# Attention's norm roots behind its projection, x transposed by quarters, early head splits, and a weight-stationary FFN up-projection

**Trace summary.** The page is one execution under the profiler, slowest core; times in us unless marked ns, Lnnn a source line. Parts: engine busy times, 40 slices in busy tenths (PEclk is TensorE's granted clock), DMA queues, the critical chain, the costliest instruction groups (busy, mean ns, idle before and its releaser), DMA issues.

```text
span 3016.1 us, 41519 instructions
## 1 busy us (share of the span) xinstructions
PE 2944.0 (98%) x14681; PEld 2473.6 (82%) x14681; DVE 1828.8 (61%) x2315; ACT 1374.8 (46%) x1898; POOL 111.5 (4%) x114
## 2 busy tenths in 40 slices
PE   7999999999999999999999999999999999999999
PEld 4678887788888889988888799997788888878877
DVE  6878878788774345554445667665544544544464
ACT  6732222433343244434444577674544444434353
POOL 0000000010110000001110000000000000000000
PEclk9999999999999999999999999999999999999999
DMA  7855545444554225543334545555455555555554
GB/s 282 298 187 189 182 180 188 147 167 160 190 187 168 91 99 188 185 137 110 111 112 147 168 152 156 158 157 174 157 185 181 187 182 186 182 191 187 188 177 161
DMA packets 144277, 515.12 MB, mean 171 GB/s; under 512 B 16240, under 2 KB 16288, under 8 KB 142256
## 3 DMA queue, kind: packets, MB, share of 16 engines
q1 hardware_dynamic: 141264, 495.01, 48.9%
q0 software_dynamic: 2912, 18.74, 1.6%
HBM read 511.55 MB, written 2.13 MB: 170 GB/s over the span
## 4 chain that ended last, share of the span: by engine, by line
PE 57%; ACT 2%; issue 2%; DVE 2%; DMA 0%; ACTq 0%; DVEq 0%
PE main L1609 48%; PE main L1602 6%; PE aux L1570 1%; ACT w_hi L584 1%; PE aux L1744 0%; PE aux L1735 0%; DVE w_lo L1005 0%; DMA hankel<-bias_by_distance 0%; PE main L1958 0%; ACT L808 0%; PE aux L1795 0%; PE main L1682 0%; DVE h_lo L1127 0%; DMA bias_by_distance<-ext 0%; DVE act_lo L1109 0%
## 5 line engine op out<-in xcount | busy, mean ns | idle before, releaser
L1005 DVE TENSOR_TENSOR w_lo<-raw,w_hi 128x1024 fp32r<-128x1024 f32 x836 | 1038.9, 1246 | 872.7 <-ACT w_hi L584 862.5
L584 ACT ACTIVATE w_hi<-raw 128x1024 fp32r<-128x1024 f32 x836 | 880.3, 1058 | 1297.9 <-PE main L1609 971.2
L1609 PE MATMUL main<-w_hi,h_hi 128*128 128x512 f32 (+1 forms) x1472 | 561.8, 382 | 6.0 <-DVE h_lo L1269 3.1
L1609 PE MATMUL main<-w_hi,h_lo 128*128 128x512 f32 (+1 forms) x1472 | 552.6, 375 | 0.0
L1609 PE MATMUL main<-w_lo,h_hi 128*128 128x512 f32 (+1 forms) x1472 | 552.3, 375 | 0.0
L1609 PE MATMUL main<-w_hi,act_hi 128*128 128x512 f32 (+1 forms) x1408 | 535.7, 380 | 2.9 <-DVE sT L1183 1.5
L1609 PE MATMUL main<-w_hi,act_lo 128*128 128x512 f32 (+1 forms) x1408 | 528.3, 375 | 0.0
L1609 PE MATMUL main<-w_lo,act_hi 128*128 128x512 f32 (+1 forms) x1408 | 527.8, 375 | 0.0
L1602 PE MATMUL main<-act_hi,w_hi 128*128 128x256 f32 (+1 forms) x960 | 322.6, 336 | 3.7 <-DVE act_lo L1109 2.9
L1602 PE MATMUL main<-act_hi,w_lo 128*128 128x256 f32 (+1 forms) x960 | 320.9, 334 | 0.0
L1602 PE MATMUL main<-act_lo,w_hi 128*128 128x256 f32 (+1 forms) x960 | 319.9, 333 | 0.0
(11 more groups left out here) (270 smaller groups left out, 2487.9 us busy)
## 6 DMA issues: line engine op xcount, KB each, us to landing
raw<-in_w_ffn_up SPq DMA_DIRECT2D x176, 512.0 KB, 3.3
gates<-in_w_side SPq DMA_DIRECT2D x128, 512.0 KB, 3.3
raw<-in_w_in_ret SPq DMA_DIRECT2D x128, 512.0 KB, 4.0
raw<-in_w_in_conv SPq DMA_DIRECT2D x120, 512.0 KB, 4.1
raw<-in_w_out SPq DMA_DIRECT2D x96, 512.0 KB, 3.4
raw<-in_w_ffn_down SPq DMA_DIRECT2D x88, 512.0 KB, 3.3
raw<-in_w_mod SPq DMA_DIRECT2D x64, 512.0 KB, 4.5
raw<-in_w_sb SPq DMA_DIRECT2D x64, 384.0 KB, 3.1
```

The source lines that it names most:

```text
L584: A(w_hi[:, slot, :], raw[:, slot, :], ACT.Copy).then_inc(hi_split, 1)
L1005: V.tensor_tensor(out=w_lo[:, slot, :], in0=raw[:, slot, :], in1=w_hi[:, slot, :].bitcast(F32), op=ALU.subtract).then_inc(lo_split, 1)
L1609: ins = mm(bank[:, c0:c1], x, w_part[:, slot, j * n + c0:j * n + c1], start=(k == 0 and j == 0 and i == 0), stop=(k == per - 1 and j == 1 ...
```

**Old kernel.**

| what | value |
|---|---|
| the profiled execution's own time | 3017.88 us |
| span of its trace | 3016.1 us |
| granted TensorE clock, mean | 0.995 |
| TensorE matmul busy | 2944.0 us, 98% |
| TensorE weight load busy (overlaps the matmuls) | 2473.6 us, 82% |
| VectorE busy | 1828.8 us, 61% |
| ScalarE busy | 1374.8 us, 46% |
| DMA, mean over the span | 171 GB/s |

**Computes.**

```python
x = rms_norm(x_after_two_layers, final_norm_w)
h = rms_norm(x, ln_mix_pre)
q_sb, k_sb, v_sb, q_dl, k_dl, v_dl = split(h @ w_in)       # 8 + 8 heads of 128
o = concat(stick_breaking_attention(q_sb, k_sb, v_sb),
           dilated_mixture(q_dl, k_dl, v_dl, rel_bias))     # a bias for each distance, from rel_bias
o = rms_norm(o, ln_head)                                    # per head
x = x + rms_norm(o @ w_out, ln_mix_post)
h = rms_norm(x, ln_ffn_pre)
g, u = split(h @ w_gate_up)                                 # 5632 columns each
x = x + rms_norm((silu(g) * u) @ w_down, ln_ffn_post)
x = x + sigmoid(rms_norm(x, ln_pli) @ w_pli_gate) * (p @ w_pli_proj)
```

**Patch.** The final norm and attention's first norm are no longer applied to x before the projection. `mix_group` takes x a quarter (512 columns) at a time in the epilogues of layer 1's output projection: the quarter is multiplied by the final norm's row for a sum of squares, and the quarter of x itself is transposed, scaled by both norms' columns (`mix_a`) and split into `mix_hi` and `mix_lo`. The product of both inverse roots is applied when a head's projection is read from PSUM. x itself is normalized later (`final_x`), between the steps of the sb heads. The bias is written to DRAM once for each partition and read back mirrored by one DMA during layer 1's last stages, so the flip product is gone. The heads are split in pairs during dil (`early_heads`), and only the last in the head of out2, whose order of steps changes and whose constant products go. The FFN's first projection keeps the weights stationary and moves 256 tokens, so its result comes out transposed; its inverse roots become a row that is broadcast by a product. The first chunk of a stage that follows a paired stage no longer waits for the last chunk's banks.

```diff
         def last_head(front, back, split, k):
-            todo = {0: ["f0", "s0", "f1", "s1"], 1: ["f2", "s2"], 2: ["f3", "s3"], 3: ["f4", "s4"], 4: ["f5", "f6", "s5"],
-                    5: ["f7", "b3", "s6"], 6: ["b4", "b5"], 7: ["b7", "s7"]}[k]
+            todo = {0: ["f0"], 1: ["f1", "s6"], 2: ["f2", "f3"], 3: ["f4"], 4: ["f5", "f6"], 5: ["f7", "b3", "b4", "b5"],
+                    6: ["b7", "s7"], 7: []}[k]
...
-            pool.wait_ge(s["x_grp"], 4)
+            pool.wait_ge(s["bT3"], 1)
+            pool.dma_start(scratch, ext[:].unsqueeze(1).to_broadcast([HEADS, P, 384])).then_inc(s["bT4"], 16)
+            pool.wait_ge(s["bT4"], 16)
+            pool.wait_ge(s["rt_y"], 17)
+            pool.dma_start(bias[:], bass.AP(tensor=scratch.tensor, offset=P - 1, ap=[[383, P], [384 * P, HEADS], [1, 256]])).then_inc(s["bT5"], 16)
...
+            def mix_group(kg, k):
+
+                if k == 2:
+                    act.wait_ge(s["x_grp"], kg + 1)
+                    for t in range(2):
+                        ins = A(dtmp[:], xf[t][:], ACT.Square, accum_out=ssq_fin[:, t, kg:kg + 1])
+                        if t == 0:
+                            ch.link(ins)
+                    ins.then_inc(s["fin_sq"], 1)
+                if k == 4:
+                    act.wait_ge(s["xT_ready"], 5 + kg)
+                    for kk in range(4):
+                        kt = 4 * kg + kk
+                        bank, c0 = norm_bank(2, kg, kk)
+                        ins = A(mix_hi[:, kt * 256:(kt + 1) * 256], bank[:, c0:c0 + 256], ACT.Copy, scale=mix_a[:, kt:kt + 1])
+                    ins.then_inc(s["h_hi_ready"], 1)
...
+            def early_heads(j):
+
+                act.wait_ge(s["a_y"], 2 * j + 3)
+                A(o_hi[:, ds(512 * j, 512)], X[:, ds(2 * D + 512 * j, 512)], ACT.Copy).then_inc(s["p_hi_ready"], 1)
...
             def ffn_up(e, par, k):
                 if k == 0:
-                    act.wait_ge(eaten, chunk_end("ffn_up", e))
-                    act.wait_ge(s["norm_rstd"], 6)
-                    act.wait_ge(s["f_T"], e + 1)
-                    for t in range(2):
-                        ins = A(fs[:, t, :], main[2 * par + t][:, 0:256], ACT.Silu, scale=scale_h[:, t:t + 1])
-                    ins.then_inc(free_a, 1)
+                    act.wait_ge(s["f_g"], e + 1)
+                    A(fs, fs, ACT.Silu).then_inc(s["f_s"], 1)
                 if k == 2:
-                    act.wait_ge(s["f_T"], e + 2)
+                    act.wait_ge(s["f_p"], e + 1)
                     pause()
-                    A(f_hi[:, ds(e * 512, 512)], aux[0][:, :], ACT.Copy).then_inc(s["f_hi"], 1)
+                    A(f_hi[:, ds(e * 512, 512)], ff, ACT.Copy).then_inc(s["f_hi"], 1)
...
+            def mix_group(kg, k):
+
+                if k == 1:
+                    if kg == 0:
+                        dve.wait_ge(s["gate_row"], 16)
+                    else:
+                        dve.wait_ge(s["fin_sq"], kg)
+                    cs = slice(kg * 512, (kg + 1) * 512)
+                    for t in range(2):
+                        ins = V.tensor_tensor(out=xf[t][:], in0=x3[:, t, cs], in1=gates[:, 1, cs], op=ALU.mult)
+                    ins.then_inc(s["x_grp"], 1)
+                if k == 5:
+                    norm_step(3, 2, None, mix_hi, mix_lo, lambda b, kt: mix_a[:, kt:kt + 1], None, kg)
+
+            def early_heads(j):
+
+                dve.wait_ge(s["p_hi_ready"], 17 + j)
+                V.tensor_tensor(out=o_lo[:, ds(512 * j, 512)], in0=X[:, ds(2 * D + 512 * j, 512)], in1=o_hi[:, ds(512 * j, 512)].bitcast(F32),
+                                op=ALU.subtract).then_inc(s["p_lo_ready"], 1)
 
...
 
             def ffn_up(e, par, k):
+                blocks = lambda ap: ap.rearrange("p (b n) -> p b n", b=2)
+                inv = inv_row[:].unsqueeze(1).to_broadcast([P, 2, 256])
                 if k == 0:
-                    dve.wait_ge(free_a, done_a["ffn_up"] + e + 1)
-                    for t in range(2):
-                        ins = V.scalar_tensor_tensor(out=ff[:, t, :], in0=main[2 * par + t][:, 256:512], scalar=scale_h[:, t:t + 1], in1=fs[:, t, :], op0=ALU.mult, op1=ALU.mult)
-                    ins.then_inc(free_d, 1)
+                    dve.wait_ge(eaten, chunk_end("ffn_up", e))
+                    V.tensor_tensor(out=blocks(fs), in0=blocks(main[2 * par][:, :]), in1=inv, op=ALU.mult).then_inc(s["f_g"], 1)
+                    V.tensor_tensor(out=blocks(ff), in0=blocks(main[2 * par + 1][:, :]), in1=inv, op=ALU.mult).then_inc(free_d, 1)
+                if k == 1:
+                    dve.wait_ge(free_d, done_d["ffn_up"] + e + 1)
+                    dve.wait_ge(s["f_s"], e + 1)
+                    V.tensor_tensor(out=ff, in0=ff, in1=fs, op=ALU.mult).then_inc(s["f_p"], 1)
                 if k == 2:
                     dve.wait_ge(s["f_hi"], e + 1)
                     sl = ds(e * 512, 512)
-                    V.tensor_tensor(out=f_lo[:, sl], in0=aux[0][:, :], in1=f_hi[:, sl].bitcast(F32), op=ALU.subtract).then_inc(s["f_lo"], 1)
+                    V.tensor_tensor(out=f_lo[:, sl], in0=ff, in1=f_hi[:, sl].bitcast(F32), op=ALU.subtract).then_inc(s["f_lo"], 1)
                     dve.wait_ge(s["f_lo"], e + 2)
+
+            def up_start(k):
+                prepare(5, ln("ffnpre"), residual, k)
+                if k == 6:
+                    for t in range(2):
+                        ins = V.tensor_scalar(out=diag[t], in0=mat("ident"), scalar1=scale_h[:, t:t + 1], scalar2=None, op0=ALU.mult)
+                    ins.then_inc(s["inv_d"], 1)
+                if k == 7:
+                    dve.wait_ge(s["inv_T"], 1)
+                    V.tensor_copy(out=inv_row[:], in_=aux[0][:, 0:256]).then_inc(s["inv_in"], 1)
+                    dve.wait_ge(s["inv_in"], 1)
...
 
                 phase(f"in{L}_ret", ret_start, lambda e, par, k: ret(L, e, k))
+                def out_step(L, e, par, k):
+                    out_layer(L, e, par, k)
+                    if L == 1:
+                        mix_group(e, k)
+                        if (e, k) == (0, 4):
+                            dve.wait_ge(s["bT2"], 1)
+                            V.tensor_tensor(out=ext[:], in0=aux[3][0:HEADS, 0:384], in1=dadd[:], op=ALU.add).then_inc(s["bT3"], 1)
+
                 phase(f"out{L}", lambda k: run_out_head(L, k, lambda j: ret(L, 7, j), lambda j: branch(j, L), lambda: side_end(SIDE_CHUNKS - 1),
                                                         gate_turn),
-                      lambda e, par, k: out_layer(L, e, par, k))
-                out_layer(L, 3, 1, 0)
...
             def sb_start(k):
-                prepare(3, ln("mixpre"), final_norm, k)
-                if k == 1:
-
-                    dve.wait_ge(s["bT2"], 1)
-                    V.tensor_tensor(out=ext[:], in0=aux[0][0:HEADS, 0:384], in1=dadd[:], op=ALU.add).then_inc(s["bT3"], 1)
+                if k == 0:
+                    out_layer(1, 3, 1, 0)
+                mix_group(3, k)
+                if k == 5:
+                    dve.wait_ge(s["out_sq"], 8)
+                    norm_sum(2, 2, rstd)
+                    dve.wait_ge(s["fin_sq"], 4)
+                    ch.link(V.tensor_reduce(out=sum_fin[:], in_=ssq_fin[:], axis=AX.X, op=ALU.add))
+                    ch.link(V.tensor_tensor(out=sum_fin[:], in0=sum_fin[:], in1=rstd[:, 0:2], op=ALU.mult))
+                    V.tensor_tensor(out=sum_fin[:], in0=sum_fin[:], in1=rstd[:, 0:2], op=ALU.mult).then_inc(s["norm_sum"], 1)
                 if k == 7:
-                    for j in range(4):
-                        dve.wait_ge(s["bT2"], j + 2)
...
+            def final_x(t, first):
+
+                xt = x3[:, t, ds(first, 512)]
+                V.scalar_tensor_tensor(out=xt, in0=xt, scalar=rstd[:, t:t + 1], in1=gates[:, 1, ds(first, 512)], op0=ALU.mult, op1=ALU.mult).then_inc(s["fin_x"], 1)
+
+            def sb_step(e, par, k):
+                head_steps(front, back, "sb", e, par, k)
+                if k == 6:
+                    if isinstance(e, int):
+                        final_x(0, 0)
+                        final_x(1, 0)
+                    elif par == 1:
+                        final_x(0, 256 * e + 256)
+                    else:
+                        final_x(1, 256 * e)
+
+            def dil_step(e, par, k):
+                if isinstance(e, int) and e == 0 and k == 3:
+                    dve.wait_ge(s["bT5"], 16)
+                head_steps(front, back, "dil", e, par, k)
+                if k in (2, 5) and par == 0 and not isinstance(e, int):
+                    early_heads(e - 2 if k == 2 else e - 1)
+
...
                 if k == 0 and not by_bank:
-                    back = 1 if paired[name] and not (isinstance(c, int) and c == 0) else 0
+                    back = 1 if paired[name] and (follows[name] or not (isinstance(c, int) and c == 0)) else 0
+                    by_last = follows[name] and isinstance(c, int) and c == 0
```

(183 more changed lines are left out.)

58 lines of the change are left out of this document (26 added, 32 removed).

**Estimate beforehand.** The prediction took TensorE, busy in 98% of the span, to bound the kernel, so time outside its projection matmuls counts. Its terms, 14 + 5 + 5 + 2 - 2 - 1 = 23 us saved, gave about 2992 us, between 2981 and 3005.

**After the run.** Change in run time: -0.26%.

The changed kernel takes 3007.25 us (median of 8 runs, 3004.30 to 3008.36) against 3015.43 us before (3009.72 to 3019.71): a ratio of 0.9974, 95% interval 0.9964 to 0.9983. It is faster by some 8 us where 23 were forecast, and outside the stated range. Their chains of work show stage by stage where the difference comes from.

What follows compares the result with a forecast made beforehand.

Steps and rivals of the forecast that it cites:

- the two bias transfers leave this path: Entry to attention: roots, flip products and both bias transfers no longer delay it; part of 14 us saved.
- the 14: Entry to attention, layer 1's end to the first chunk's last piece: 37.9 - 16.7 - 3.5 - 4 = 14 us saved.
- The wait for the last quarter of x: Entry to attention: 4 us of waiting allowed for x's last quarter, subtracted from the saving.
- the transposes with the bias product: Entry to attention: transposing x estimated at 3.5 us for 32 transposes, three quarters inside the projection before.
- 5 us back at the entry to the output projection: Entry to the second output projection: without warm-up and late splits, 5 of 11.6 us come back.
- 1 us lost to more work in the dil heads: Dilated heads: more work on ScalarE and VectorE costs 1 us.
- the transposes saved are mostly eaten by products with fewer columns: FFN chunk: 192 products of 256 columns at 0.1178 us take 22.62 us against 22.83; 22 x 0.21 = 5 us saved.
- The new inverse roots ahead of the first chunk: Before the first FFN chunk: the new row of inverse roots costs about 2 us.
- The way to a slower kernel that was named: FFN: 256-column matmuls start every 0.125 us beside new evictions, costing 26 us more, about 3024 us; slower 0.03.
- Dropping its transposes and the waits for its banks: Last FFN chunk: without its transposes and the bank waits, 2 us more saved.

**Why the prediction was wrong.**

**The main cause: the new bias write holds up the weights.** The change writes the bias to DRAM once per partition, 1536 KB from only 8 source rows, during layer 1's output projection. That write took 34.2 us, and weight pieces issued beside it landed after about 25 us in place of 3.4; ScalarE waited 17.06 us for one, and TensorE stood for 10.71 us. With the bias written once (12 KB, the mirroring left out) the kernel took 2995.62 us in place of 3007.25, and the stretch from layer 1's end to a steady first attention stage 125.6 us in place of 138.7. With the same 1536 KB written from another tile of 128 partitions (the bias left out) it took 2995.05 us, so it is the shape of the source and not the bytes. Held back until the first attention heads, the write moved the wait there: 3012.02 us. How the write slows the weight pieces inside the DMA engines no run shows.

**The step that failed: "the two bias transfers leave this path".** The prediction took the flip product, which mirrored the bias on TensorE, and both transfers off the entry to attention as a pure saving, part of 14 us in all, and put what the new write does to the weight loads on the same DMA engines at nothing. The transfers did leave the entry: from layer 1's last product to the end of the first attention chunk the changed kernel takes 18.5 us in place of 37.9. But layer 1's own last products take 92.0 us in place of 75.6, and the heads behind the first chunk 1.4 us more, so that the entry gave 1.6 us (140.2 to 138.7). Of the 16.4 us more in layer 1, the transposes of x and the bias product that moved there are 3.5 (79.1 us with the bias written once); the other 12.9 are the wait and what follows it.

With the bias written once the entry gives 14.6, close to the 14, but not term by term, and that is in part luck. The wait for the last quarter of x, allowed at 4 us, was 0.8 in the changed kernel and 0.7 with the bias written once; against that, the transposes with the bias product took 4.3 and not 3.5, and the heads behind lost 1.3. TensorE's wait in the changed kernel (engine, line, what it waited for, us in total, times, longest):

```profile
PE main L1728 <- DVE quarters L1175: 0.8, 1, 0.8
```

**The wait cost more than its length.** The stretch grew by 13.1 us for a wait of 10.7. Behind the wait eight transposes took 1.94 us in place of 0.87, and the 96 products after them 23.52 in place of 22.39. The granted clock was 0.50 from 1677 to 1680 us, where it was 1.00 in the undisturbed stretch; products with 512 columns then started 0.42 us apart (1678.44, 1678.87, 1679.29) in place of 0.233.

```profile
1677.00:1680.00 3.00, 3.00 (x10) 2.52 (x9) 0.05 (x1) 1.14 (x2) 0.49 (x1) 0.50 0.64 212
```

(The row gives a stretch of us, its length, the busy us of TensorE's matmuls, its weight loads, VectorE, ScalarE and GpSimd, then TensorE's granted clock, the DMA share and GB/s.) The Trainium skill (TensorE: Matmul & The Clock Gate, Part 1) names the two levels 1.2 and 2.4 GHz and puts an idle array on the lower one; the row agrees, with 0.50 behind the wait.

**Dil heads (attention's second eight) and the second output projection: 4.6 us, forecast 4.** The change splits these heads for the projection while they run and no longer all behind them. The prediction counted 5 us back at the entry to the output projection and 1 us lost to more work in the dil heads. With the heads split late again, in the old order of steps, both together took 253.1 us in one run, against 249.1 in the changed kernel and 253.6 before: the splits and their order, not the warm-up products (products of constants that only keep TensorE busy) that went, make nearly all of it. They cost the dil heads 1.4 us.

**The FFN's first projection: right in the mechanism, its gain half the size.** The prediction said that the transposes saved are mostly eaten by products with fewer columns. In the changed kernel 4056 of these took 479.96 us, 0.1183 us each, where 0.1178 was forecast: 192 take 22.72 us, and a chunk saves 0.11 us in place of 0.21, 2.3 us over 21 chunks in place of 5. The new inverse roots ahead of the first chunk were put at 2 us; with that chunk's slower products they cost 0.7: from the end of the output projection to the end of that chunk it was 34.2 us before and is 34.9. The way to a slower kernel that was named, 0.125 us per product beside the new evictions, did not come about.

**The last FFN chunk: 4 us and not 2.** Dropping its transposes and the waits for its banks was put at 2 us. The second FFN projection now runs as 1056 products without a break in 246.40 us, 2.2 us less: the transposes are gone, and its first 12 products, which took 4.58 us before at a granted clock of 0.66 in the mean from 2654.80 to 2659.80 us, are no longer slow. The 1.9 us that TensorE had stood ahead of them are gone too. Those fall into the first projection's stretch, so that its 3.5 us, near the 3 forecast, are luck: half the gain per chunk, a cheaper start and a wait counted elsewhere.

The forecast of faster was right; the time, 2992 us with an upper end of 3005, was not. It is close to what the kernel takes once the write is out of the way (2995), in part because errors in its other terms cancel; no run here has the complete computation at that time.

**What to carry to other kernels.**

A transfer that is moved off the critical path can still hold up the loads that feed it: here one write made weight pieces land after 25 us in place of 3.4. Before moving one, look at how long it will keep the DMA engines busy, from how many source rows it reads, and which loads are in flight then; and look for a copy that can be read from many partitions, since with the same bytes that was the difference between 34.2 and 7.4 us here. A wait that the profile puts down to "issue" is worth following through the other engines' idle times, here to a weight piece that ScalarE awaited.

**What the runs showed of the hardware.**

1536 KB written to DRAM took 34.2 us from 8 source rows, 19.6 us from 16, 12.2 us from 32 and 7.4 us from 128 partitions with 12 KB each. With 8 rows the write's queue kept 42.9% of 16 DMA engines busy, with 16 rows 90.9%. The Trainium skill (DMA: Bandwidth & Descriptors, Rules for kernel authors) says that an outermost dimension of fewer than 16 confines a transfer to at most that many engines; the shares with 8 and 16 rows agree. With 32 rows, though, the 16 engines together spent 122 us on the write, where they spent 224 with 8 rows and 233 with 16; from 128 partitions it was 63. What this comes from, the number of rows, how often each is read or the partitions they lie in, stays open.

While the 8-row write ran, the weight loads, issued from another engine's queue, took seven times as long (25.3 us against 3.4), although the total moved was only 0.68 + 1.17 = 1.85 MB in 15 us. That a piece waits for its packets on the engines that the write keeps busy fits these shares; no run here shows the engines one by one.

Products of 256 columns with the weights stationary cost 0.1183 us, and products of 512 columns 246.40 / 1056 = 0.2333: half the columns take half the time within 1.5%, although the stationary operand is loaded twice as often.
